# Rotary embedding split over ScalarE and VectorE, and another order of the projections in the B tiles

### What is the reference?

```python
h = einsum('bsd,de->bse', x, w_in)                 # 4096 x 1024 tokens, projected to qa ka va ga qb kb vb gb
qa, ka, qb, kb = rope(...)                         # first 16 of each head's 64 columns: x1*cos - x2*sin, x2*cos + x1*sin
# mixer A: 8 heads, causal bands of 128 at dilations 1, 4 and 16, merged by their denominators
# mixer B: 8 query heads on 2 KV heads, one band of 128, with a learned sink per head
mix = concatenate([oa * silu(ga), ob * silu(gb)])
y = layer_norm(2 ** 0.25 * x + einsum('bse,ed->bsd', mix, w_o))
# outputs also: the last 2048 rows of mixer A's K and V, the last 128 of B's; and the same layer
# for the sample tokens against caches of 2048 (A) and 128 (B) rows
```

### Which lines change?

ScalarE copies the two halves of the RQ or RBQ bank crosswise into SBUF; VectorE then does two multiplications and one addition over 128 partitions, with a table of cos and signed sin that is twice as large. ScalarE also copies the 16 rotary columns of each K head to a small tile, from which VectorE rotates them, and K's bank no longer waits for VectorE. In B tiles BQ 0 to 2 move up to steps 0 to 2, BK, BKT and BV go back to steps 3 to 5, and the piece that fetches the rotated rows moves from step 5 to step 3. Three staging buffers of mixed rows are left of four; both mixers load their tables two tiles ahead.

```diff
@@ constants: the two halves of the rotary table, now full width, one 512 KB block per tile
-    c["CS"] = np.ascontiguousarray(np.concatenate([cos[TOKEN][:, f].T, sin[TOKEN][:, f].T], axis=0))
+    cc, ss = cos[TOKEN][:, f].T, sin[TOKEN][:, f].T
+    tab = np.stack([np.concatenate([cc, cc], axis=0), np.concatenate([-ss, ss], axis=0)], axis=1)
+    c["CS"] = np.ascontiguousarray(tab.reshape(128, 2, 8, 512).transpose(2, 0, 1, 3).reshape(8, 128, 1024))
@@ _plan, B tiles
-            for at, u in ((0, ("RBQ", 0, T + 1, 0)), (0, ("BK", 0, T + 1, 0)), (1, ("BV", 0, T + 1, 0)), (2, ("BKT", 0, T + 1, 0)),
-                          (2, ("BQ", 0, T + 1, 0)), (3, ("BQ", 1, T + 1, 0)), (4, ("BQ", 2, T + 1, 0))):
+            for at, u in ((0, ("RBQ", 0, T + 1, 0)), (0, ("BQ", 0, T + 1, 0)), (1, ("BQ", 1, T + 1, 0)), (2, ("BQ", 2, T + 1, 0)),
+                          (3, ("BK", 0, T + 1, 0)), (4, ("BKT", 0, T + 1, 0)), (5, ("BV", 0, T + 1, 0))):
                 fill.setdefault(base + at, []).append(u)
-            piece(base + 5, "qrot", T + 1)
+            piece(base + 3, "qrot", T + 1)
@@ build, buffers (mbuf(k) becomes fnum[k] % 3)
-    mst = [place(8192 + 1024 * i, [128, 512], BF16) for i in range(4)]
+    mst = [place(8192 + 1024 * i, [128, 512], BF16) for i in range(3)]
-    cs = [place(24576 + 2048 * i, [128, 512], F32) for i in range(2)]
+    cs = [place(14336 + 4096 * i, [128, 2, 512], F32) for i in range(2)]
+    rc = place(22528, [128, 512], F32)
+    kx = [place(11264 + 512 * i, [128, 4, 2, 16], F32) for i in range(2)]
-    csB = place(59392, [128, 512], F32)
@@ pe_bank: when TensorE may write a unit bank again
         if w:
-            if w[0] in ("K", "BK"):
-                e.wait_ge(m_ea.sem, m_ea.at[w])
-                if not out_k(w):
-                    e.wait_ge(m_ed.sem, m_ed.at[(w, 3)])
-            elif w[0] == "Q" and w[1] == 0 and w[2] < 4:
+            if w[0] == "Q" and w[1] == 0 and w[2] < 4:
...
             else:
-                e.wait_ge(m_ed.sem, m_ed.at[(w, 4)])
+                e.wait_ge(m_ed.sem, m_ed.at[(w, 0)])
@@ act_unit
+        if kind in ("RQ", "RBQ"):
+            n, b = ROPEU.index(u), rbB if kind == "RBQ" else rb
+            e.wait_ge(m_un.sem, m_un.at[u])
+            if n:
+                e.wait_ge(m_ed.sem, m_ed.at[(ROPEU[n - 1], 2)])
...
+            e.copy(out=b[0:64, :], in_=bank[64:128, :]).then_inc(m_ea.sem, 1)
+            e.copy(out=b[64:128, :], in_=bank[0:64, :]).then_inc(m_ea.sem, 1)
+            return
...
             else:
                 if n >= 2:
+                    e.wait_ge(m_ed.sem, m_ed.at[(KU[n - 2], 3)])
+                e.copy(out=kx[kbuf[u]], in_=bank.rearrange("p (r h d) -> p r h d", r=4, h=2)[:, :, :, 0:16]).then_inc(m_ea.sem, 1)
+                if n >= 2:
                     e.wait_ge(m_un.sem, m_un.at[transposed(KU[n - 2])])
                 e.copy(out=kb[kbuf[u]][:, :], in_=bank[:, :]).then_inc(m_ea.sem, 1)
@@ dve_unit, RQ and RBQ
-            e.scalar_tensor_tensor(out=b[0:64, :], in0=bank[64:128, :], scalar=-1.0, in1=t[64:128, :], op0=ALU.mult, op1=ALU.mult).then_inc(m_ed.sem, 1)
-            e.tensor_tensor(out=b[64:128, :], in0=bank[0:64, :], in1=t[64:128, :], op=ALU.mult).then_inc(m_ed.sem, 1)
-            e.wait_ge(m_ed.sem, at[(u, 1)])
-            e.tensor_tensor(out=bank[0:64, :], in0=bank[0:64, :], in1=t[0:64, :], op=ALU.mult).then_inc(m_ed.sem, 1)
-            e.tensor_tensor(out=bank[64:128, :], in0=bank[64:128, :], in1=t[0:64, :], op=ALU.mult).then_inc(m_ed.sem, 1)
+            e.wait_ge(m.sem, m.at[T])
+            e.wait_ge(m_ea.sem, m_ea.at[(u, "swap1")])
...
+            e.tensor_tensor(out=rc[:, :], in0=bank[:, :], in1=t[:, 0], op=ALU.mult).then_inc(m_ed.sem, 1)
+            e.tensor_tensor(out=b[:, :], in0=b[:, :], in1=t[:, 1], op=ALU.mult).then_inc(m_ed.sem, 1)
...
-            e.tensor_tensor(out=rot[n % 2][:, :], in0=bank[:, :], in1=b[:, :], op=ALU.add).then_inc(m_ed.sem, 1)
+            e.tensor_tensor(out=rot[n % 2][:, :], in0=rc[:, :], in1=b[:, :], op=ALU.add).then_inc(m_ed.sem, 1)
@@ dve_unit, K and BK
-            kp = (out if out_k(u) else bank[:, :]).rearrange("p (r h d) -> p r h d", r=4, h=2)
+            kp = out.rearrange("p (r h d) -> p r h d", r=4, h=2) if out_k(u) else kx[kbuf[u]]
@@ sp_unit, the load of a coming tile's table (t_rot side alike)
-            if kind == "RBQ" and T + 1 < 8:
-                e.dma_start(out=csB[:, :], in_=dc["CS"][:, (T + 1) * 512:(T + 2) * 512]).then_inc(m_csb.sem, 16)
+            if kind == "RBQ" and T + 2 < 8:
+                e.dma_start(out=cs[T % 2].rearrange("p x f -> p (x f)"), in_=dc["CS"][T + 2]).then_inc(m_csb[T % 2].sem, 16)
```

More of the change, by code:

```diff
@@ L446, in build @@
     m_cs = [tally("cos_sin_in%d" % i, 16) for i in range(2)]
-    m_csb = tally("b_cos_sin_in", 16)
+    m_csb = [tally("b_cos_sin_in%d" % i, 16) for i in range(2)]
     m_un = tally("unit_mm")
@@ L458, in build @@
     m_mix = tally("mix_done")
-    m_mo = [tally("mix_rows_out%d" % i, 16) for i in range(4)]
+    m_mo = [tally("mix_rows_out%d" % i, 16) for i in range(3)]
     m_mi = [tally("mix_tile_in%d" % i, 16) for i in range(2)]
@@ L507, in mbuf @@
     def mbuf(k):
-        return fnum[k] % 4
+        return fnum[k] % 3
     last_step = {}
@@ L543, in count_unit @@
         kind, j, T, x = u
+        if kind in ("K", "BK") and not out_k(u):
+            m_ea.add((u, "rope"))
+        if kind in ("RQ", "RBQ"):
+            m_ea.add((u, "swap0"))
+            m_ea.add((u, "swap1"))
         if kind in ACTU:
@@ L553, in count_unit @@
         if kind in ("RQ", "RBQ"):
-            for o in range(5):
+            for o in range(3):
                 m_ed.add((u, o))
@@ L630, in build @@
         m_cs[t % 2].add(t)
-        m_csb.add(t)
+        m_csb[t % 2].add(t)
         m_mi[t % 2].add(t)
@@ L961, in act_unit @@
         kind, j, T, x = u
+        bank = bankU[ubank[u]]
+        if kind in ("RQ", "RBQ"):
+            n, b = ROPEU.index(u), rbB if kind == "RBQ" else rb
+            e.wait_ge(m_un.sem, m_un.at[u])
+            if n:
+                e.wait_ge(m_ed.sem, m_ed.at[(ROPEU[n - 1], 2)])
+            if (kind, T) == ("RBQ", 0):
+                for m in m_vo:
+                    e.wait_ge(m.sem, m.n)
+                e.wait_ge(m_ed.sem, m_ed.at[(VLONG[-1], 0)])
+            e.copy(out=b[0:64, :], in_=bank[64:128, :]).then_inc(m_ea.sem, 1)
+            e.copy(out=b[64:128, :], in_=bank[0:64, :]).then_inc(m_ea.sem, 1)
+            return
         if kind not in ACTU:
             return
-        bank = bankU[ubank[u]]
         e.wait_ge(m_un.sem, m_un.at[u])
@@ L1150, in dve_unit @@
             isb = kind == "RBQ"
[L1151 to L1156, removed]
+            t, b = cs[T % 2], (rbB if isb else rb)
+            m = (m_csb if isb else m_cs)[T % 2]
             n = ROPEU.index(u)
+            e.wait_ge(m.sem, m.at[T])
+            e.wait_ge(m_ea.sem, m_ea.at[(u, "swap1")])
             if n:
[L1159 to L1163, removed]
-            e.scalar_tensor_tensor(out=b[0:64, :], in0=bank[64:128, :], scalar=-1.0, in1=t[64:128, :], op0=ALU.mult, op1=ALU.mult).then_inc(m_ed.sem, 1)
-            e.tensor_tensor(out=b[64:128, :], in0=bank[0:64, :], in1=t[64:128, :], op=ALU.mult).then_inc(m_ed.sem, 1)
-            e.wait_ge(m_ed.sem, at[(u, 1)])
-            e.tensor_tensor(out=bank[0:64, :], in0=bank[0:64, :], in1=t[0:64, :], op=ALU.mult).then_inc(m_ed.sem, 1)
-            e.tensor_tensor(out=bank[64:128, :], in0=bank[64:128, :], in1=t[0:64, :], op=ALU.mult).then_inc(m_ed.sem, 1)
+                e.wait_ge(m_ed.sem, at[(ROPEU[n - 1], 2)])
+            e.tensor_tensor(out=rc[:, :], in0=bank[:, :], in1=t[:, 0], op=ALU.mult).then_inc(m_ed.sem, 1)
+            e.tensor_tensor(out=b[:, :], in0=b[:, :], in1=t[:, 1], op=ALU.mult).then_inc(m_ed.sem, 1)
             if n >= 2:
@@ L1174, in dve_unit @@
                 e.wait_ge(m_un.sem, m_un.at[LASTSP])
-            e.wait_ge(m_ed.sem, at[(u, 3)])
-            e.tensor_tensor(out=rot[n % 2][:, :], in0=bank[:, :], in1=b[:, :], op=ALU.add).then_inc(m_ed.sem, 1)
+            e.wait_ge(m_ed.sem, at[(u, 1)])
+            e.tensor_tensor(out=rot[n % 2][:, :], in0=rc[:, :], in1=b[:, :], op=ALU.add).then_inc(m_ed.sem, 1)
         elif kind == "V" and T >= 4:
@@ L1496, in pool_piece @@
                 e.wait_ge(m_un.sem, m_un.at[("SHR", 0, 0, 0)])
-                e.wait_ge(m_ed.sem, m_ed.at[(("RQ", 0, 7, 0), 4)])
+                e.wait_ge(m_ed.sem, m_ed.at[(("RQ", 0, 7, 0), 2)])
                 e.wait_ge(m_q3.sem, m_q3.at[(0, 3)])
@@ L1540, in sp_unit @@
             n = ROPEU.index(u)
-            e.wait_ge(m_ed.sem, m_ed.at[(u, 4)])
+            e.wait_ge(m_ed.sem, m_ed.at[(u, 2)])
             dst = t_rot[:, T * 512:(T + 1) * 512] if kind == "RQ" else t_rotb[T]
@@ L1544, in sp_unit @@
             if kind == "RQ" and T + 2 < 8:
-                e.dma_start(out=cs[T % 2][:, :], in_=dc["CS"][:, (T + 2) * 512:(T + 3) * 512]).then_inc(m_cs[T % 2].sem, 16)
```

(12 more changed lines are left out.)

### What did one profiled run look like?

One profiled execution on the slowest core, in us unless ns is written; L12 is line 12 of the kernel. 1 busy time (PEld: TensorE's weight loads), 2 busy tenths in 40 slices (PEclk: granted clock), 3 DMA queues, 4 the chain that ended last, 5 costly groups with the idle time before them and its releaser, 6 DMA issues.

```text
span 1048.2 us, 25050 instructions; the slowest of 8 cores (1019.3 to 1048.2 us)
## 1 busy us (share of the span) xinstructions
PE 828.8 (79%) x8788; PEld 481.9 (46%) x8788; DVE 649.3 (62%) x1314; ACT 586.9 (56%) x934; POOL 50.9 (5%) x78
## 2 busy tenths in 40 slices
PE   2678679879789898787897975799898958888765
PEld 1555446536546556465564542444444424343322
DVE  1436355666675766668465652458758668786686
ACT  0344157647556674576768644556757526555562
POOL 1000000111000110010000000000000000000000
PEclk9989889969989898899798988899999978889888
DMA  9877734668674876664550337217343656433443
GB/s 149 144 134 158 141 74 72 109 136 127 173 127 81 156 139 152 128 117 108 112 148 16 79 58 197 57 46 196 92 131 103 155 129 176 110 114 100 140 134 131
DMA packets 139510, 127.06 MB, mean 121 GB/s; under 512 B 63244, under 2 KB 119836, under 8 KB 137468
## 3 DMA queue, kind: packets, MB, share of 16 engines
q1 hardware_dynamic: 108764, 100.58, 35.2%
q0 software_dynamic: 30624, 24.88, 18.5%
HBM read 111.55 MB, written 37.83 MB: 143 GB/s over the span
## 4 chain that ended last, share of the span: by engine, by line
PE 46%; DMA 17%; DVE 12%; issue 11%; ACT 7%; SPq 6%; DVEq 1%; ACTq 0%; POOL 0%; POOLq 0%
PE ps_u L851 15%; PE ps_u L863 10%; PE ps_u L858 7%; PE scores L887 4%; PE ps_o L925 4%; DMA arena<-ca 3%; PE ps_d L941 3%; DMA t_v<-arena 3%; DMA arena<-arena 2%; ACT arena L1059 2%; DMA arena<-wA 2%; SPq L1578 2%; DMA pkva<-arena 2%; DMA arena<-c_CS 2%; DMA arena<-t_rotb 1%
## 5 line engine op out<-in xcount | busy, mean ns | idle before, releaser
L851 PE MATMUL ps_u<-xT_sb,arena 128*128 128x512 bf16 x1024 | 263.6, 404 | 40.3 <-DMA xT_sb<-xT 16.0
L1059 ACT ACTIVATE arena<-scores 128x1024 bf16<-128x1024 f32 (+1 forms) x236 | 238.2, 1016 | 90.8 <-PE scores L887 89.7
L1373 DVE TENSOR_TENSOR arena<-arena 128x1024 bf16<-128x1024 bf16 (+1 forms) x236 | 160.3, 683 | 114.5 <-ACT arena L1059 113.1
L863 PE MATMUL ps_u<-arena,xT_sb 128*128 128x128 bf16 x2560 | 167.1, 227 | 27.8 <-DVE arena L1199 16.9
L863 PEld LDWEIGHTS ps_u<-arena,xT_sb 128*128 128x128 bf16 x2560 | 155.1, 102 | 40.9 <-issue 36.7
L851 PEld LDWEIGHTS ps_u<-xT_sb,arena 128*128 128x128 bf16 x1024 | 97.1, 102 | 161.4 <-issue 76.4
L887 PE MATMUL scores<-arena 64*128 64x128 bf16 (+1 forms) x1616 | 111.7, 256 | 50.4 <-DMA arena<-t_rotb 37.5
L858 PE MATMUL ps_u<-arena 128*128 128x512 bf16 x512 | 125.2, 397 | 20.0 <-DVE arena L1431 11.4
L925 PE MATMUL ps_o<-arena 128*64 128x128 bf16 (+1 forms) x1616 | 102.4, 244 | 30.0 <-DVE arena L1389 14.6
L1048 ACT COPY arena<-ps_u 128x512 f32<-128x512 f32 x64 | 37.6, 587 | 126.9 <-PE ps_u L851 122.9
L887 PEld LDWEIGHTS scores<-arena 64*128 64x128 bf16 x1616 | 58.7, 115 | 102.0 <-issue 101.1
(11 more groups left out here) (149 smaller groups left out, 773.1 us busy)
## 6 DMA issues: line engine op xcount, KB each, us to landing
arena<-ca SPq DMA_DIRECT2D x48, 256.0 KB, 6.6
arena<-x SPq DMA_DIRECT2D x21, 512.0 KB, 5.6
y<-arena SPq DMA_DIRECT2D x21, 512.0 KB, 3.5
xT_sb<-xT POOLq DMA_DIRECT2D x8, 1024.0 KB, 11.7
pkva<-arena SPq DMA_DIRECT2D x32, 256.0 KB, 4.3
arena<-t_v SPq DMA_DIRECT2D x15, 512.0 KB, 5.6
arena<-ca POOLq DMA_DIRECT2D x48, 128.0 KB, 6.8
xT_sb<-x SPq DMA_DIRECT2D x11, 512.0 KB, 5.2
```

The costliest lines, as they stand in the source:

```text
L851: mm = e.matmul(bank[:, :], lhsT=w[:, kc, c:c + 128], rhs=rhs, start=(kc == 0), stop=(kc == 7))
L863: mm = e.matmul(bank[:, r * 128:(r + 1) * 128], lhsT=xT[:, T, kc, r * 128:(r + 1) * 128], rhs=w[:, kc, c:c + 128], start=(kc == 0), stop=( ...
L1059: e.activation(out=pT[i % 3][:, :, lo:], in_=scores[i % 2][:, :, lo:], func=AF.Exp, scale=0.125).then_inc(m_ex.sem, 1)
L1373: e.tensor_tensor(out=p, in0=p, in1=m, op=ALU.mult).then_inc(m_mk.sem, 1)
```

### What were the times without the change?

| | |
|---|---|
| median of 3 runs | 1043.99 us (1040.58 to 1054.91) |
| profiled execution, its own time | 1049.77 us |
| its span on the slowest core (3) | 1048.2 us |
| spans of the eight cores | 1019.3 to 1048.2 us |
| PE busy | 828.8 us (79%) |
| DVE busy | 649.3 us (62%) |
| ACT busy | 586.9 us (56%) |
| chain that ended last | PE 46%, DMA 17%, DVE 12%, issue 11%, ACT 7%, SyncE's queue 6% |
| moved by DMA | 127.06 MB, mean 121 GB/s |

### What happened to the run time?

Faster: a run takes 1.0% less time than it did.

The changed kernel took 1031.71 us (median of 4 runs, 1027.44 to 1032.53) against 1043.32 us of the kernel before beside it (median of 4). The ratio is 0.9898, with a 95% interval of 0.9859 to 0.9937: 10.6 us faster, about 1%, where 22 us were forecast. The gain is worked out from the ratio; the two medians lie 11.6 us apart. The profiled execution took 1027.44 us, and its slowest core is core 2. Ratios and medians are those of the fast executions; in some others the cores of one die show a lower clock, and the time is longer.

What follows compares the result with a forecast made beforehand. TensorE was taken as busiest in the B tiles, interrupted at boundaries by the rotated Q rows' return. Terms -29 + 3 - 5 + 7 + 2 = -22 us took 1044 to 1022 us, range 1004 to 1040 us.

Steps and rivals of the forecast that it cites:

- The first step that failed: B tile boundaries: earlier BQ 2 and loads take 29 of 37.5 us of TensorE's waits for rotated Q rows away.
- that head start: B tile boundaries: BQ 2 and loads two steps earlier, about 10 us, into which an average wait of 5.4 us fits.
- The second step that failed: Whole sum: TensorE's removed waits, 29 us at boundaries and 5 us at K's bank, were counted as time gained.
- 3 us of new waits: Seven B tiles: BKT follows BK by one step instead of two, with VectorE's rotation between; 3 us lost.
- the 5 us that were counted: K and V projections: K's bank no longer waits for VectorE; 5 us of 16.9 us of waits counted as gain.
- 7 us were counted for the longer loads in the first stretch: First stretch: table of twice the bytes, a 14.11 us load half again as long in one place on the chain.
- 2 us for ScalarE's copies and the third staging buffer: ScalarE's added copies in front of its exps, and the staging buffer's loss: 2 us slower.
- The strongest way to the other side: Boundary waits move to BKT and BV, 20 us return, two table loads lengthen the early chain: 1068 us; over 2% slower 0.05.

### Why the prediction had the direction and missed the size

**The outcome and its main cause.** 1022 us were forecast, 22 us faster; measured were 10.6 us faster in the first comparison (0.9898) and 0.9883 in a second one. The cause is the order of the units in the B tiles: with that order alone the kernel stood at 0.9925 of before, 7.8 us faster, and TensorE's waits for the rotated Q rows fell from 28.8 to 8.0 us as the mean of the cores. With the new rotation and all that goes with it alone, in the old order, it stood at 1.0026. On top of the order the new rotation does give something: the B part, from the first exp of mixer B on, took 430.7 us before, 431.1 with the rotation alone, 422.4 with the order alone, and 413.9 and 415.8 with both. That a bank which comes back earlier is worth something only where the tile is not held at its boundary anyway is the likely reason; it was not tried by itself.

**The first step that failed: 29 of 37.5 us of boundary waits taken away.** TensorE waits at the start of a B tile until the rotated rows of Q have come back from DRAM; the new order has their copies and their fetch issued two steps earlier. The average wait, 5.4 us, was compared with that head start, put at 10 us. Yet the seven waits were not alike. On the core that was read they were 4.7 us at the first tile, 16.9 us at the second, and 16.0 us in the other five. The change took away all of those 16.0 us. The first tile's rows are fetched by another piece, which the change does not touch, and it still waits 3.7 us. The second still waits 11.4 us. Before, its copies were issued 10 us after their input was ready, as SyncE's queue stood until the rows of V and of the mixer's output had gone to DRAM (9.8 and 7.6 us of standing). Now they are issued early (on core 0, 17 us after the first exp of mixer B instead of 37.5), but 3 MB of loads (the LayerNorm vectors, three x blocks, a table) lie in the DMA queues ahead of them, beside 2 MB of weights that GpSimd loads; the last of the six landed 11.24 us after its issue, and the fetch gained only 7 us (42.4 to 35.5 us after that exp). With 2.5 MB of these loads moved behind, the waits for rotated rows fell from about 10 to 2.6 us. On the core that was read 22.5 us went (37.5 to 15.0), and as the mean of all cores 19 (28.8 to 9.8, counted from the first exp of mixer B). The eight cores had between 25.8 and 38.1 us of this wait; the 37.5 us of the core that was read stood near the upper end.

The Trainium skill's page "DMA: Bandwidth & Descriptors", section "Queues, rings and completion order", says that each SDMA engine takes the descriptors of one ring in order, and that a DMA is spread over up to 16 such rings of its issuing engine. The trace agrees: behind 3 MB of loads of the same engine the last copy landed 11.24 us after its issue, and 2.7 us after it (640.11 to 642.79 us) when 2.5 MB of them came behind.

**The second step that failed: a wait removed taken as time won.** The sum did so throughout, apart from 3 us of new waits in front of K's transposition and V (BKT and BV). Those did not show up. Others did, at the output projections and at P times V, mostly for VectorE and in one group for ScalarE: five groups rose by 11 us in all as the mean of the cores (2.3 to 5.0, 0.2 to 3.6, 0.5 to 2.5, 2.1 to 4.1 and 0.8 to 2.0 us). All waits of TensorE in the B part fell by 13.3 us (76.6 to 63.3), and the part became 17 us shorter (15 in the second profiled execution); the rest goes with a granted clock that was 0.931 there after 0.914. A direct trial of "a wait is time": with the first Q unit (BQ 0) issued ahead of the rotary one (RBQ), the wait for the rotary bank fell from 6.8 to 0.5 us, and the B part stayed as it was (415.7 against 415.8 us), since new waits for ScalarE and VectorE took its place.

**K's bank: a row read wrongly.** 16.9 us of TensorE's waits at the K and V projections were put down to VectorE's first operation on K, and so read as K's bank. In the B tiles (11.7 of these 16.9 us on that core, 12.4 as the mean of the cores) it was the rotary bank: the V matmuls reuse that bank, and wait in the program for the rotation's last operation. It ended at 715.85 us and they started at 716.00; K's short operation ran from 715.77 to 715.98, right beside it. Hence K's copy had less to win than was granted to it, and the rotation more; the 5 us that were counted are near the 5.6 us by which this wait did fall (12.4 to 6.8), for another reason than the one given.

**The twice as large table: no wait, but a loss in that part.** 7 us were counted for the longer loads in the first stretch, 2 us for ScalarE's copies and the third staging buffer. TensorE's waits in the part before mixer B did not grow (118.8 to 118.1 us), and the load with twice the bytes was no slower on the chain of work that ended last: 14.38 us where it had been 14.11, on the same core. Its share is gone from the slowest core's chain, but seven of the eight cores still have 12.8 to 15.2 us of table loads on theirs, where all eight had 14.3 to 16.8 before. The part did get longer all the same: 601 and 599 us as the mean of the cores in the two profiled kernels with the old rotation, 603 to 606 in the six with the new one. That is one execution of each, whose cores lie 17 to 32 us apart in this part, so the size, some 4 us, is rough. With it goes a granted clock of 0.909 to 0.915 where it was 0.921. What lowers the clock there was not tried, and the cause stays open.

**The terms again, as measured.** For TensorE's waits in the B part the sum had -29 for the rotated rows, +3 for new waits and -5 for the bank, -31 us together; measured were -19.0, +11.3 and -5.6, or -13.3 us. For the table and ScalarE's copies it had +9 us; the part ahead of mixer B became 2 to 5 us longer. So the gain was put 18 us too large and the loss 4 to 7 us too large, and the second error took part of the first away.

**The strongest way to the other side**, a slower kernel, had the waits move to K's transposition and V (BKT and BV), at 1068 us. They moved, but by 11 us and to other units.

### What carries over to other kernels?

A row that says "n waits, so many us in total" is to be taken apart by place before it is priced: here one wait was nearly half of the sum and had causes of its own, a queue that stood until earlier stores had landed, and bulk loads issued ahead of small copies. A wait that is put down to a short operation right behind a long one may belong to the long one; the ends of both, and the operation that the program names in its wait, tell. And of the waits that the busiest engine lost here (24.6 us), with two others at 60% beside it, 11.3 us returned as waits for them: try removing one before counting all.

### What did the runs show of the hardware?

An elementwise pass on 64 partitions cost what one on 128 did. Before, VectorE's operations on half the partitions, and on all:

```profile
L1168 DVE TENSOR_TENSOR ps_u<-ps_u,arena 64x512 f32<-64x512 f32 x16 | 11.4, 710 | 0.5
L1164 DVE SCALAR_TENSOR_TENSOR arena<-ps_u,arena 64x512 f32<-64x512 f32 x16 | 11.1, 693 | 40.5 <-PE ps_u L851 32.3 <-DMA arena<-c_CS 7.9
L1167 DVE TENSOR_TENSOR ps_u<-ps_u,arena 64x512 f32<-64x512 f32 x16 | 11.1, 692 | 2.1 <-DVE arena L1165 0.5
L1176 DVE TENSOR_TENSOR arena<-ps_u,arena 128x512 bf16<-128x512 f32 x16 | 11.1, 691 | 1.7
```

And ScalarE's copies after the change, by shape:

```profile
L1023 ACT COPY arena<-ps_u 128x512 f32<-128x512 f32 x16 | 9.4, 586 | 26.4 <-PE ps_u L867 14.1 <-DMA pkva<-arena 12.2
...
L976 ACT COPY arena<-ps_u 64x512 f32<-64x512 f32 x16 | 9.3, 582 | 22.0 <-PE ps_u L855 21.8
L977 ACT COPY arena<-ps_u 64x512 f32<-64x512 f32 x16 | 9.2, 577 | 0.4
```

So five operations of VectorE became two of ScalarE (577 and 582 ns) and three of VectorE (681 to 692 ns). No pass of VectorE became shorter by working on all partitions; 2 of 5 passes changed the engine. The Trainium skill's page "VectorE: DVE Perf Modes", section "Why `tensor_reduce` can't reduce along partition axis", has each partition as a pipeline of its own along the free dimension; the trace agrees as to time, with 710 ns for 64 partitions and 691 for 128. The same section of the Trainium skill says that there is "no cross-lane path"; for a shift by half the partitions the measurement says otherwise, and it decides. VectorE before and ScalarE after did move data from one half of the partitions to the other, without a price that the trace would show: VectorE's operation with its output in the other half took 693 ns (L1164), the one that stayed in its half 692 ns (L1167).

The spans of the eight cores, which do the same amount of work, lie 22 us apart in one execution of the changed kernel (1004.0 to 1025.9 us), twice what the change brought. The part up to mixer B alone ends between 588 and 614 us in the kernel before.
